# A streaming encoder block on 8 cores: part of the output projection and its LayerNorm moved into the attention of the last head

## The chip, the cores and the metric

The program runs on 8 cores of one Trainium2 chip, the same program on each, with no traffic between them. A core has a matrix engine (TensorE, PE in the rows), a vector engine (VectorE, DVE), an activation engine (ScalarE, ACT), a general one (GpSimd, POOL), a queue engine that here only starts transfers (SyncE, SP), and 16 DMA engines shared by all transfers. The metric is the device time of the slowest core in microseconds (us). A difference under about 0.5% can't be told from none.

## The reference

The block computes attention, a convolution branch, a gate between the two, an output projection with a LayerNorm, and a squared-ReLU MLP with another LayerNorm.

```python
a = p[:, :, 0] - lam * p[:, :, 1]                       # two softmaxes per head, 8 heads
att = rms_norm(att, subln_g[l]) * (1.0 - lam_init)
...
g = jax.nn.sigmoid(gates + b_gate[l])
g_att, g_conv = jnp.split(g, 2, axis=-1)
mixed = jnp.einsum('bsd,de->bse', g_att * att + g_conv * conv, w_out[l])
h = layer_norm(DEEPNORM_ALPHA * h + mixed, ln1_g[l], ln1_b[l])
ff = jnp.square(jax.nn.relu(jnp.einsum('bsd,df->bsf', h, w_ff1[l])))
ff = jnp.einsum('bsf,fd->bsd', ff, w_ff2[l])
h = layer_norm(DEEPNORM_ALPHA * h + ff, ln2_g[l], ln2_b[l])
```

Batch 4, sequence 4096, width 1024, 8 heads, MLP width 4096. Two cores share a sequence: each owns 16 blocks of 128 queries (2048 tokens).

## The kernel before

**Stages.** First the convolution branch; then eight heads of attention, one after another; then the output projection and the MLP, in four groups of 512 tokens. Each engine has one instruction stream in a fixed order, and waits on semaphores.

**Heads and slots.** The attention of a head is cut into 72 batches of at most four key blocks (`make_batches`). Query block j has 2j+2 key blocks, so its batches are one for j=0 and 1, two for j=2 and 3, up to eight for j=14 and 15. One batch is a slot. PE goes through slots in pairs: the score matmuls (L820) of the next pair, then the pieces of other work planned for this pair, then the value matmuls (L839) of this pair. ACT does one exponential per slot (L1029); two score buffers exist, so PE is at most one pair ahead. DVE masks the last batch of each query block, and normalizes a block one to three slots after its last batch.

**Units in slots.** `make_slots` plans the other work: units of 8 matmuls each (L796, L800), cut into two halves of 4, each half put at a slot. A `proj` unit projects queries, keys and values of the next head. A `gate` unit (128 gate channels for 512 tokens) serves the gated merge of a head. The units take PSUM banks 6 and 7 in turn, so a unit waits until the unit two before it has been taken out of its bank. In heads 1 to 6 the gate units are those of the head before. The last head (h=7) has no next head to project; it has 8 gate units of head 6 (`("gate", h - 1, i)`) and 8 of its own.

**Gate, merge, transpose.** ACT takes a gate unit out of its bank with a tanh (`sigmoid`, L1046) into the buffers sA and sC, in stream order between the exponentials. For heads 0 to 6 there is one pair of buffers, so the tanh of the third unit waits for the first merge (`s_merge`). The merge (`merge`, L1321 to L1324, three DVE passes, two slots after its second unit) needs the transposed attention attT of that head for 512 tokens, and waits for it (`d_att`). attT is made by a DMA transpose of the whole head (`turn_att`, L421) that SP starts once the last query block of the head is normalized, some two slots into the next head; the four merges of a head all wait for that one transfer. The last head's transposes are four, one per 512 tokens, and its gates have eight buffers (`sl`).

**Loads at the start of the last head.** GpSimd starts the gate weights of head 6 (`wg`, L501, 512 KB) and the output projection's weights (`Wout`, L642, 2 MB) at slot 0; SP starts the transpose of head 6, the LayerNorm rows and three MLP weight tiles behind one another.

**Behind the last head.** `mix(tg)` projects 512 tokens: 64 matmuls (L862), two PSUM banks per 128 tokens. DVE adds the residual (`res1`, L1385, from the loaded `xo`), takes the statistics and normalizes (`stats1`, `normalize1`); ACT does the square root in between (`std`) and the bfloat16 copy (`cast`), SP transposes that copy into h1T (`turn_h1`). `ff1(tg)` is the MLP's first product (32 groups of 8 matmuls, L906), `ff2` its second. The order on PE is mix(0), mix(1), ff1(0), ff2(0), ff1(1), mix(2), ff2(1), ff1(2), mix(3), ff2(2), ff1(3), ff2(3).

## Time and profile before

| what | value |
|---|---|
| time, median of 3 runs | 1784.65 us (1778.8 to 1788.94) |
| profiled execution, span of the slowest core (6) | 1785.7 us, all that is shown of its own time |
| spans of the 8 cores in it | 1761.2 to 1785.7 us |
| PE busy over the span | 1652.8 us, 93% |
| DVE, ACT, POOL busy | 53%, 46%, 25% |
| chain that ended last, share of PE | 79% |

The profile names an instruction by its line and by the tiles it writes and reads (out<-in); buffer numbers are left out. A row of a timeline stands for one or several like instructions in a row; a bracket at its end is the idle time of the engine before it and what ended that time. A matmul's duration in a row overlaps the next one's, so the cost of a group is read as the distance between the starts of two rows.

### The profile page before, as it was taken

The page shows a single profiled execution, that of the slowest core. Times are in us where ns is not written, and L with a number is a line of the kernel's source. Part 1 is how long each engine was busy: PE and PEld are TensorE (multiplying, and loading weights), DVE is VectorE, ACT ScalarE, POOL GpSimd, SP SyncE. Part 2 cuts the span into 40 slices and gives each one's busy share as a digit, 9 for nine tenths or more (in the row PEclk, how much of TensorE's full clock was granted, in tenths as well). Part 3 has the DMA queues.
Part 4 walks back from the last instruction along what each step waited for, and adds up shares of the span by engine and source line. Part 5 has one row for each costly group of instructions (what it writes and reads, how often), then busy time and mean ns, then how long its engine had stood idle before and what let it go on. Part 6 is the DMA issues. An engine that isn't in the chain of part 4 may idle for free.

```text
span 1785.7 us, 42584 instructions; the slowest of 8 cores (1761.2 to 1785.7 us)
## 1 busy us (share of the span) xinstructions
PE 1652.8 (93%) x15584; PEld 1038.8 (58%) x15584; DVE 939.2 (53%) x2465; ACT 825.8 (46%) x946; POOL 453.2 (25%) x961
## 2 busy tenths in 40 slices
PE   3799987989999999999999999979799999999997
PEld 1466665447777677667777777656344444444443
DVE  4536235736465655656556565543662265373534
ACT  2111121467777677667777777768332131131220
POOL 2123125734343433434334343311100000000000
PEclk9877898999999999999999999999999999999999
DMA  9645479111342432425325121191445556454541
GB/s 141 105 102 119 105 142 158 28 28 37 67 73 41 77 58 43 85 34 85 60 41 85 20 34 20 14 195 23 136 151 162 169 195 181 158 198 143 188 165 71
DMA packets 156298, 175.74 MB, mean 98 GB/s; under 512 B 120256, under 2 KB 133952, under 8 KB 147264
## 3 DMA queue, kind: packets, MB, share of 16 engines
q1 hardware_dynamic: 131520, 109.34, 23.6%
q0 software_dynamic: 24576, 63.68, 18.8%
q8 instruction: 130, 2.13, 0.5%
q14 instruction: 72, 0.59, 0.1%
HBM read 181.10 MB, written 34.60 MB: 121 GB/s over the span
## 4 chain that ended last, share of the span: by engine, by line
PE 79%; DVE 6%; issue 5%; DMA 5%; ACT 3%; POOL 1%; DVEq 0%; ACTq 0%; SPq 0%; POOLq 0%
PE P L796 14%; PE P L906 12%; PE P L839 12%; PE P L937 11%; PE P L820 8%; PE P L703 7%; PE P L800 7%; ACT PT L1029 2%; PE P L765 2%; PE P L862 2%; PE P L718 2%; PE P L926 2%; DMA xo_bf<-xoT 1%; DMA ud<-ust 1%; DMA U<-ud 1%
## 5 line engine op out<-in xcount | busy, mean ns | idle before, releaser
L1029 ACT ACTIVATE PT<-P,cst 128x1024 bf16<-128x1024 f32 (+1 forms) x576 | 581.4, 1063 | 216.3 <-PE P L820 212.2
L839 PE MATMUL P<-VX,PT 128*128 128x129 bf16 x4352 | 309.1, 222 | 17.1 <-DVE PT L1288 7.3
L839 PEld LDWEIGHTS P<-VX,PT 128*128 128x128 bf16 x4352 | 279.7, 98 | 51.9 <-issue 22.5
L820 PE MATMUL P<-KQ 64*128 64x128 bf16 x4352 | 191.9, 219 | 21.6 <-ACT PT L1029 13.7
L1278 DVE CAST VX<-P 128x128 bf16<-128x128 f32 x256 | 74.5, 291 | 248.7 <-PE P L796 245.8
L796 PE MATMUL P<-wqkv,xo_bf 128*128 128x384 bf16 x1024 | 199.2, 330 | 4.5 <-DVE rb L1282 4.3
L1084 ACT ACTIVATE hr<-P,cst 128x512 f32<-128x512 f32 x128 | 85.9, 684 | 206.4 <-PE P L906 206.4
L598 POOL TENSOR_TENSOR kq<-ra,rb 128x64 bf16<-128x64 f32 (+1 forms) x256 | 112.7, 440 | 265.4 <-DVE rb L1282 265.1
L820 PEld LDWEIGHTS P<-KQ 64*128 64x128 bf16 x4352 | 131.4, 94 | 64.7 <-issue 29.6
L703 PE MATMUL P<-xo_bf,wgl 128*128 128x512 bf16 x512 | 130.1, 419 | 26.2 <-DMA xo_bf<-xoT 26.2
L796 PE MATMUL P<-wqkv,xn 128*128 128x256 bf16 x1024 | 144.2, 277 | 9.0 <-DVE rb L1282 4.8
L906 PE MATMUL P<-h1T,W 128*128 128x512 bf16 x608 | 132.5, 379 | 0.0
L796 PEld LDWEIGHTS P<-wqkv,xo_bf 128*128 128x128 bf16 x1024 | 92.0, 99 | 68.4 <-issue 10.4
L800 PE MATMUL P<-xo_bf,wg 128*128 128x512 bf16 x512 | 126.0, 385 | 1.0 <-DVE rb L1282 0.4
L1424 DVE TENSOR_TENSOR hidT<-hr 128x512 bf16<-128x512 f32 x128 | 85.6, 690 | 68.2 <-ACT hr L1084 68.1
L937 PE MATMUL P<-W,hidT 128*128 128x512 bf16 x544 | 118.6, 379 | 1.2 <-ACT hr L1084 1.2
L666 POOL DMA_DIRECT2D y<-h x16 | 8.6, 534 | 423.1 <-DVE h L1375 423.1
L796 PEld LDWEIGHTS P<-wqkv,xn 128*128 128x128 bf16 x1024 | 90.8, 98 | 40.0 <-issue 10.4
L964 ACT ACTIVATE sgb<-P,pv 128x512 f32<-128x512 f32 (+1 forms) x48 | 29.6, 616 | 181.1 <-PE P L703 181.1
L1411 DVE SCALAR_TENSOR_TENSOR h<-h,P 128x512 f32<-128x512 f32 x32 | 20.1, 683 | 170.2 <-PE P L937 161.9
L599 POOL TENSOR_TENSOR kq<-rb,ra 128x64 bf16<-128x64 f32 (+1 forms) x256 | 109.5, 428 | 0.0
L703 PEld LDWEIGHTS P<-xo_bf,wgl 128*128 128x128 bf16 x512 | 53.4, 106 | 95.3 <-issue 75.6
(130 smaller groups left out, 2072.0 us busy)
## 6 DMA issues: line engine op xcount, KB each, us to landing
W<-wfb SPq DMA_DIRECT2D x39, 1024.0 KB, 4.9
Wb<-wfb SPq DMA_DIRECT2D x25, 1024.0 KB, 4.8
wfb<-w_ff POOLq DMA_DIRECT2D x16, 1024.0 KB, 9.0
xo<-xown POOLq DMA_DIRECT2D x16, 512.0 KB, 4.2
y<-h POOLq DMA_DIRECT2D x16, 512.0 KB, 3.0
wqkv<-w_qkv POOLq DMA_DIRECT2D x8, 768.0 KB, 7.8
ud<-ust SPq DMA_DIRECT2D x16, 320.0 KB, 4.7
U<-ud SPq DMA_DIRECT2D x16, 320.0 KB, 3.7
```

What stands on the lines that cost most here:

```text
L598: po.tensor_tensor(out=QK[:, :, 0, :], in0=RA[:, cs, 0, :], in1=RB[:, cs, 1, :], op=ALU.subtract)
L599: po.tensor_tensor(out=QK[:, :, 1, :], in0=RB[:, cs, 0, :], in1=RA[:, cs, 1, :], op=ALU.add).then_inc(s["s_qk"], 1)
L703: mm = pe.matmul(bank, k.wgl[c % NG][:, kk, part * 128:(part + 1) * 128], rhs, start=(kk == 0), stop=(kk == KC - 1))
L796: mm = pe.matmul(P8[:, u.bank, c0:384], block_tokens(k, kk, u.i), k.wqkv[u.h % 2][:, kk, c0:384], start=(kk == 0), stop=(kk == KC - 1))
L800: mm = pe.matmul(P8[:, u.bank, :], k.wg[:, kk, part * 128:(part + 1) * 128], own_tokens(k, kk, u.i // 2), start=(kk == 0), stop=(kk == KC ...
L820: mm = pe.matmul(P8[:, 2 * b.buf + c, i * 128:(i + 1) * 128], KQ[64 * c:64 * c + 64, key_block(sl), :], KQ[64 * c:64 * c + 64, 3 * b.j + 1 ...
L839: mm = pe.matmul(P8[:, 4 + b.jj % 2, c * 129:(c + 1) * 129], pt[:, c, i * 128:(i + 1) * 128], k.VX[b.h % 2][:, sl, 0:129], start=(b.first ...
L906: mm = pe.matmul(P8[:, f % 4, :], k.W[q % NW][:, c, (f % 4) * 128:(f % 4 + 1) * 128], k.h1T[:, c, :], start=(c == 0), stop=(c == KC - 1))
L937: mm = pe.matmul(P8[:, 4 * hf + tbl, :], k.hidT[:, 8 * g8 + fl, tbl * 128:(tbl + 1) * 128], k.W[q % NW][:, fl, :], start=(g8 == 0 and fl = ...
L1029: ac.activation(out=k.PT[b.n % NP][:, :, 0:n], in_=P8[:, 2 * b.buf:2 * b.buf + 2, 0:n], func=AF.Exp, bias=cst[:, 0:1], scale=0.125).then_i ...
L1084: ac.activation(out=k.hr[f % 4][:, :], in_=P8[:, f % 4, :], func=AF.Relu, bias=cst[:, 0:1], scale=1.0).then_inc(s["s_relu"], 1)
L1424: ve.tensor_tensor(out=k.hidT[:, f, :], in0=hr, in1=hr, op=ALU.mult).then_inc(s["s_hid"], 1)
```

## The change

All eight units of head 6's gates move from slots 16 to 33 of the last head to slots 3 to 13. The last head's own gates stand at other slots from 21 on. Eight new units of a third kind, `mix`, project the first 512 tokens (formerly mix(0)) in slots 28 to 51, through banks 6 and 7. Their residual add, statistics and normalization stand in DVE's slots, the inverse root of the variance is taken on GpSimd with a power (no square root on ACT, no reciprocal on DVE for these four), and the copy for the transpose stands in ACT's slots, six slots after the projection. The last merge of the last head stands behind the fourth tile of ff1(0). mix(1) stands behind ff1(0). The last head's gates use sA and sC, and the `sl` buffers are gone. GpSimd starts two `xo` loads (512 KB each) right behind Wout. One MLP weight tile fewer is loaded early, and the last head's transposes wait only for the merges whose columns they overwrite.

```diff
         if h == H - 1:
-            at += [(16 + 2.5 * i, "gate", h - 1, i) for i in range(8)]
-            at += [(46 + 3.2 * i, "gate", h, i) for i in range(8)]
+            at += [(3 + 1.5 * i, "gate", h - 1, i) for i in range(8)]
+            at += [(x, "gate", h, i) for i, x in enumerate((21, 23.5, 38, 40.5, 53, 56, 62, 65))]
+            at += [(x, "mix", 0, i) for i, x in enumerate((28, 30.5, 33, 35.5, 43, 45.5, 48, 50.5))]
...
     def turn_att(h, lo, hi):
...
-            sp.wait_ge(s["s_merge"], 4 * h)
+            sp.wait_ge(s["s_merge"], 4 * (h - 1) + hi // 4)
...
-    for q in range(3):
+    for q in range(2):
         load_w(q)
-    for tg in range(4):
-        turn_att(H - 1, 4 * tg, 4 * tg + 4)
+    turn_att(H - 1, 0, 4)
+    turn_att(H - 1, 4, 8)
+    turn_h1(0)
+    turn_h1(1)
+    turn_att(H - 1, 8, 12)
+    turn_h1(2)
+    turn_h1(3)
+    turn_att(H - 1, 12, 16)
     sp.wait_ge(s["s_pv"], k.batches_to[H])
-    for q in range(3, NW):
+    for q in range(2, 4):
         load_w(q)
-    for tb in range(4):
-        turn_h1(tb)
+    sp.wait_ge(s["s_merge"], 4 * H)
+    load_w(4)
...
                 po.dma_start(out=k.Wout[:, :, :], in_=k.w_out[:, :].rearrange("(k p) n -> p k n", p=128)).then_inc(s["d_wout"], 16)
-        if b.h == H - 1 and i == 38:
+                po.wait_ge(s["s_qk"], NB * H)
+                for tb in range(2):
+                    load_xo(tb)
+        if b.h == H - 1 and i == 16:
             po.wait_ge(s["s_gate"], 8 * b.h)
             load_wg(k, b.h)
...
+    def inverse(tb):
+        mv = k.bmv[tb % 2]
+        po.wait_ge(s["s_var"], tb + 1)
+        mark(po.tensor_scalar(out=mv[:, 2:3], in0=mv[:, 1:2], scalar1=1.0, scalar2=LN_EPS, op0=ALU.mult, op1=ALU.add))
+        po.tensor_tensor(out=mv[:, 3:4], in0=mv[:, 2:3], in1=cst[:, 3:4], op=ALU.pow).then_inc(s["s_std"], 1)
...
+            elif u.kind == "mix":
+                tb, hf = u.i // 2, u.i % 2
+                mm = pe.matmul(P8[:, u.bank, :], k.cm[:, kk, tb * 128:(tb + 1) * 128],
+                               k.Wout[:, kk, hf * 512:(hf + 1) * 512], start=(kk == 0), stop=(kk == KC - 1))
...
-    mix(0)
...
-    mix(1)
     for tg in range(4):
         ff1(tg)
-        if 0 < tg < 3:
+        if tg < 3:
             mix(tg + 1)
...
-        if u.h < H - 1:
-            dst = k.sC if part else k.sA
-            if u.index >= 2:
-                ac.wait_ge(s["s_merge"], u.index // 2)
-        else:
-            dst = k.sl[u.i]
...
+        dst = k.sC if part else k.sA
+        if u.index >= 2:
+            ac.wait_ge(s["s_merge"], u.index // 2)
...
+        while waiting and waiting[0][0] <= n:
+            cast(waiting.pop(0)[1])
+        waiting += [(n + 6, u.i // 2) for u in slots[n].done("mix") + slots[n + 1].done("mix") if u.i % 2]
...
+        for u in slot.done("mix"):
+            res1(u.i // 2, u.i % 2)
+            if u.i % 2:
+                stats1(u.i // 2)
+                rows.append((n + 2, u.i // 2))
+        while rows and rows[0][0] <= n:
+            normalize1(rows.pop(0)[1])
...
+            if tg == 0 and f == 3:
+                merge(*ready.pop(0)[1])
```

**PE at the start of the last head.** In both pieces PT is the exponentials, VX the values, KQ keys and queries, wg the gate weights; scores and values carry other line numbers after the change. Before, nothing but attention stands here:

```order
L820 MATMUL P<-KQ_122 128x128 x16
L839 MATMUL P<-VX_123,PT_125 128x129 x8
L839 MATMUL P<-VX_123,PT_126 128x129 x4
L820 MATMUL P<-KQ_122 128x128 x16
L839 MATMUL P<-VX_123,PT_127 128x129 x8
L839 MATMUL P<-VX_123,PT_128 128x129 x8
L820 MATMUL P<-KQ_122 128x128 x12
L839 MATMUL P<-VX_123,PT_124 128x129 x8
L839 MATMUL P<-VX_123,PT_125 128x129 x8
L820 MATMUL P<-KQ_122 128x128 x16
L839 MATMUL P<-VX_123,PT_126 128x129 x4
L839 MATMUL P<-VX_123,PT_127 128x129 x8
```

After the change, gate units of head 6 stand in every pair:

```order
L844 MATMUL P<-KQ_114 128x128 x16
L824 MATMUL P<-xo_bf,wg 128x512 x8
L863 MATMUL P<-VX_115,PT_119 128x129 x8
L863 MATMUL P<-VX_115,PT_120 128x129 x8
L844 MATMUL P<-KQ_114 128x128 x12
L824 MATMUL P<-xo_bf,wg 128x512 x12
L863 MATMUL P<-VX_115,PT_116 128x129 x8
L863 MATMUL P<-VX_115,PT_117 128x129 x8
L844 MATMUL P<-KQ_114 128x128 x16
L824 MATMUL P<-xo_bf,wg 128x512 x12
L863 MATMUL P<-VX_115,PT_118 128x129 x4
L863 MATMUL P<-VX_115,PT_119 128x129 x8
```

The first gate unit of head 6 stood behind the scores of slots 18 and 19; it now stands behind those of slots 4 and 5. The second piece ends with the pair of slots 8 and 9: its 12 matmuls are the second half of unit 3 and all of unit 4, ahead of the values of slots 8 and 9.

**ACT in the same slots.** Rows L1029 (L1046 after the change) are exponentials, one per slot, and the rows that write sA or sC are the tanh of gate units (L1056 after the change). Before the change the first of these came behind the exponentials of slots 18 and 19. After it, from the exponential of slot 5:

```order
L1046 ACTIVATE PT_120<-P,cst 128x1024
L1056 ACTIVATE sA<-P,pvh 128x512
L1046 ACTIVATE PT_116<-P,cst 128x1024
L1046 ACTIVATE PT_117<-P,cst 128x1024
L1056 ACTIVATE sC<-P,pvh 128x512
L1046 ACTIVATE PT_118<-P,cst 128x2x256
L1046 ACTIVATE PT_119<-P,cst 128x1024
L1056 ACTIVATE sA<-P,pvh 128x512
L1046 ACTIVATE PT_120<-P,cst 128x1024
L1046 ACTIVATE PT_116<-P,cst 128x1024
L1056 ACTIVATE sC<-P,pvh 128x512
L1056 ACTIVATE sA<-P,pvh 128x512
```

The third tanh (the second row that writes sA) stands behind the exponentials of slots 8 and 9, and everything behind it, from the exponential of slot 10 on, waits with it.

**PE behind the last head.** Before:

```order
L800 MATMUL P<-xo_bf,wg 128x512 x4
L839 MATMUL P<-VX_123,PT_128 128x129 x8
L839 MATMUL P<-VX_123,PT_124 128x129 x8
L862 MATMUL P<-Wout,cm 128x512 x128
L906 MATMUL P<-h1T,W_149 128x512 x32
L906 MATMUL P<-h1T,W_150 128x512 x32
```

After, from the last values to the second product of the first group:

```order
L863 MATMUL P<-VX_115,PT_119 128x129 x8
L863 MATMUL P<-VX_115,PT_120 128x129 x8
L863 MATMUL P<-VX_115,PT_116 128x129 x8
L924 MATMUL P<-h1T,W_141 128x512 x32
L924 MATMUL P<-h1T,W_142 128x512 x32
L924 MATMUL P<-h1T,Wb_153 128x512 x32
L924 MATMUL P<-h1T,Wb_154 128x512 x32
L924 MATMUL P<-h1T,Wc 128x512 x32
L924 MATMUL P<-h1T,W_141 128x512 x32
L924 MATMUL P<-h1T,W_142 128x512 x32
L924 MATMUL P<-h1T,Wb_153 128x512 x32
L881 MATMUL P<-Wout,cm 128x512 x64
L955 MATMUL P<-Wb_154,hidT 128x512 x32
```

128 matmuls that stood ahead of the first product (h1T is its input, hidT its output) are gone from there; 64 stand behind it.

## Rows read from the trace of the kernel before

**Rows 1.** Windows of core 6: from:to length, busy of each engine (instructions), clock, DMA share, GB/s
```profile
1157.10:1188.60 31.50, 21.16 (x303) 15.41 (x300) 15.22 (x69) 21.03 (x22) 9.71 (x22) 0.95 1.12 146
...
1199.00:1211.00 12.00, 12.00 (x142) 7.86 (x142) 6.83 (x19) 10.14 (x12) 2.61 (x4) 1.00 0.23 81
...
1188.60:1259.70 71.10, 67.76 (x893) 47.11 (x894) 28.03 (x79) 59.13 (x64) 7.48 (x16) 0.98 0.30 75
1259.70:1303.50 43.80, 32.49 (x128) 13.44 (x129) 28.87 (x49) 6.64 (x9) 5.55 (x11) 0.88 0.60 171
1303.50:1785.70 482.20, 470.21 (x2178) 212.65 (x2175) 227.20 (x345) 105.01 (x168) 12.27 (x23) 0.99 0.48 162
```

**Rows 2.** Timeline of PE behind the last head: start, us, engine, line, operation, count [idle, releaser]
```profile
1259.68 7.07 PE L862 MATMUL P<-Wout,cm 128*128 128x512 bf16 x32
1272.79 13.31 PE L862 MATMUL P<-Wout,cm 128*128 128x512 bf16 x48 [6.04 <-DVE h L1385]
...
1294.98 8.75 PE L862 MATMUL P<-Wout,cm 128*128 128x512 bf16 x32 [4.57 <-DVE h L1385]
1303.57 20.88 PE L906 MATMUL P<-h1T,W 128*128 128x512 bf16 x96
...
1360.19 13.97 PE L937 MATMUL P<-Wb,hidT 128*128 128x512 bf16 x64 [1.20 <-ACT hr L1084]
```

**Rows 3.** Timeline of PE around the third projection
```profile
1470.69 13.98 PE L862 MATMUL P<-Wout,cm 128*128 128x512 bf16 x64
1484.50 7.07 PE L937 MATMUL P<-Wb,hidT 128*128 128x512 bf16 x32
```

**Rows 4.** Timeline of GpSimd as the last head begins
```profile
1158.47 0.91 POOL L642 DMA_DIRECT2D Wout<-w_out  x1
```

**Rows 5.** Timeline of the SyncE queue, the seventh head's transpose
```profile
1162.35 20.26 SPq L421 DMA_TRANSPOSE attT<-att  x1
```

**Rows 6.** DMA issues of 1155 to 1200 us: kilobytes, us from issue to landing
```profile
Wout<-w_out POOLq DMA_DIRECT2D x1, 2048.0 KB, 27.2
...
wg<-w_gate POOLq DMA_DIRECT2D x1, 512.0 KB, 5.7
...
attT<-att SPq DMA_TRANSPOSE x1, 26.1
```

**Rows 7.** DMA issues of the whole execution, one line
```profile
xo<-xown POOLq DMA_DIRECT2D x16, 512.0 KB, 4.2
```

**Rows 8.** Timeline of DVE at the seventh head's first merge
```profile
1188.63 0.69 DVE L1321 SCALAR_TENSOR_TENSOR sA<-sA,attT 128x512 f32<-128x512 f32 x1 [1.08 <-DMA attT<-att]
...
1190.03 0.69 DVE L1324 TENSOR_TENSOR cm<-sA,sC 128x512 bf16<-128x512 f32 x1
```

**Rows 9.** Timeline of PE in the last head at full clock
```profile
1201.01 1.10 PE L839 MATMUL P<-VX,PT 128*128 128x129 bf16 x16
1202.04 0.64 PE L820 MATMUL P<-KQ 64*128 64x128 bf16 x16
1202.61 1.90 PE L800 MATMUL P<-xo_bf,wg 128*128 128x512 bf16 x8
1204.35 1.10 PE L839 MATMUL P<-VX,PT 128*128 128x129 bf16 x16
```

**Rows 10.** Timeline of ACT in the last head
```profile
1201.76 0.69 ACT L1046 ACTIVATE sA<-P,pvh 128x512 f32<-128x512 f32 x1 [0.39 <-DVE cm L1324]
...
1211.80 6.35 ACT L1029 ACTIVATE PT<-P,cst 128x1024 bf16<-128x1024 f32 x6 [1.09 <-PE P L820]
```

**Rows 11.** DMA issues of 1215 to 1230 us, the last head's gate weights
```profile
wg<-w_gate POOLq DMA_DIRECT2D x1, 512.0 KB, 6.8
```

**Rows 12.** Timeline of PE on core 0, after an idle of 7.57 us
```profile
1164.69 1.03 PE L820 MATMUL P<-KQ 64*128 64x128 bf16 x12 [7.57 <-issue]
...
1168.99 0.52 PE L820 MATMUL P<-KQ 64*128 64x128 bf16 x12
```

**Rows 13.** Timeline of DVE, one pass of a LayerNorm
```profile
1277.86 1.27 DVE L1373 SCALAR_TENSOR_TENSOR h<-h,bmv,pr 128x1024 f32<-128x1024 f32 x1
```

More of the change, by code:

```diff
@@ L654, in program_pool @@
             rope(u)
+        while spread_ready and spread_ready[0][0] <= n:
+            tb = spread_ready.pop(0)[1]
+            inverse(tb)
+            load_xo(tb + 2)
+        spread_ready += [(n + 1, u.i // 2) for u in slot.done("mix") if u.i % 2]
         prev = b if b.last else None
     root(prev)
-    def load_xo(tb):
-        if tb >= 2:
-            po.wait_ge(s["s_res1"], 2 * (tb - 1))
-        po.dma_start(out=k.xo[tb % 2][:, :], in_=k.xown[tb * 128:(tb + 1) * 128, :]).then_inc(s["d_xo%d" % (tb % 2)], 16)
     def store(tb):
@@ L1090, in program_act @@
             relu(tg, f)
-            if f % 6 == 2 and f // 6 < 4:
-                std(ln_place(2, 4 * (tg - 1) + f // 6) if tg else ln_place(1, 4 + f // 6))
-        if tg == 0:
-            for tb in range(4, 8):
-                cast(tb)
-        elif tg < 3:
+            if tg and f % 6 == 2 and f // 6 < 4:
+                std(ln_place(2, 4 * (tg - 1) + f // 6))
+        if tg < 3:
             ln1(tg + 1)
@@ L1107, in program_dve @@
     own = Chain(ve, s["s_dve"])
+    mix_bank = {u.i: u.bank for u in units if u.kind == "mix"}
     def tables():
@@ L1347, in program_dve @@
             merge(*ready.pop(0)[1])
-        ready += [(n + 2, (u.h, u.i // 2)) for u in slot.done("gate") if u.i % 2]
+        ready += [(n + 2 if u.index < 8 * H - 1 else len(slots), (u.h, u.i // 2)) for u in slot.done("gate") if u.i % 2]
         if n + 2 < len(slots) and slots[n + 2].b.last:
             mask(slots[n + 2].b)
+        for u in slot.done("mix"):
[5 more added lines that the diff above has]
+            normalize1(rows.pop(0)[1])
     difference(diff)
```

170 lines of the change are left out of this document (84 added, 86 removed).

## The prediction

> **What bounds the kernel now.** I read the spans of the cores first: core 6 ends last, and all my sums are made on it. The windows by stage come next [rows 1]. From 1303.5 us, where the MLP begins, PE is busy 470.2 of 482.2 us at clock 0.99: a PE bound, where nothing is to be won. Between 1259.7 (last values of the last head) and 1303.5 it is busy 32.5 of 43.8 us at clock 0.88. The timeline of PE shows why [rows 2]: it projects 1024 tokens with gaps of 6.04 and 4.57 us and one smaller, released by DVE's residual add, and parts of it are slow (48 matmuls in 13.31 us, where 64 take 13.81 later, [rows 3]). Here LayerNorm latency bounds. The last head has two halves: for 31.5 us PE is busy 21.2 us, then for 71.1 us it is busy 67.8 us [rows 1]. The first half has room, and the change fills it. What else happens there decides the case.
>
> At 1158.47 GpSimd starts Wout, 2 MB [rows 4]. At 1162.35 SP starts the transpose of head 6 [rows 5]; it lands 26.1 us later, at 1188.45, and Wout at 1158.47 + 27.2 = 1185.7 [rows 6]. The first merge of head 6 starts at 1188.63, released by that transfer after a DVE wait of 1.08 us [rows 8]. So before the change the merge arrives nearly together with its data: that early half is free of gate units because they sit at slot 16 and later.
>
> **The change part by part.**
>
> *Behind the last head.* The whole stretch of 43.8 us goes [rows 1]. Of its 128 matmuls, 64 return behind ff1(0), at the price of mix(2), which stands in the same place of the second group and costs 1484.50 - 1470.69 = 13.8 us without a gap [rows 3]. They cover the 1.2 us that PE waits at the head of ff2(0) [rows 2]. ff1(0) needs h1T of the first 512 tokens, cast six slots after their projection and so ready by about slot 60, and two early weight tiles; the third is asked for at the end of the head and needed 14 us later. I cost these at nothing. Sum: -43.8 + 13.8 - 1.2 = **-31.2 us**.
>
> *Head 6's gates at slots 3 to 13.* Their tanh outputs go to the single pair sA, sC. The tanh of unit 2 stands in ACT's order behind the exponentials of slots 8 and 9 and waits for the first merge, which waits for the transpose. Behind it on ACT stand all further exponentials; on PE unit 4 waits for bank 6, and behind unit 4 the values of slot 8. So ACT, PE and DVE all stop near slot 9 until the transpose is in. Nothing that I see brings it sooner: its issue follows the end of head 6, and Wout is still ahead of it. Units 0 to 3 before the stop, and the first unit's wait for wg (5.7 us to landing, [rows 6]), are covered by it.
>
> The merge starts at 1188.63, to which I add 2.8 us: the transpose landed 2.8 us after Wout, a tail that it ran without Wout beside it; two xo loads now follow Wout at once, and sharing halves the tail's rate. Bounds: 0 (they don't matter) and 8.4 us (it comes in behind both, 4.2 us each, [rows 7]). The merge takes 1190.03 + 0.69 - 1188.63 = 2.1 us [rows 8], the tanh 0.7 [rows 10], and 0.1 for the hand-over. PE resumes at 1188.6 + 2.8 + 2.1 + 0.8 = 1194.3.
>
> *What PE then has left.* The head has 272 key blocks with two score and two value matmuls each. 42 blocks are scored and 28 valued, so 460 and 488 matmuls remain, with 20 units (4 of head 6, 8 gates, 8 mix). At full clock 16 values cost 1.03 us, 16 scores 0.57, a unit 1.74 (distances of starts, [rows 9]): 31.4 + 16.4 + 34.8 = 82.6 us.
>
> *What is lost beside it.* The same count for the kernel before, from the scores of slots 22 and 23 (the last 12 of which start with the merge) on, gives 380 scores, 400 values, 14 units: 13.5 + 25.8 + 24.4 = 63.7 us of work, in 71.1 us. So 7.2 us were lost to low clock, to waits for ACT (six exponentials take 6.35 us, that is 2.12 a pair, [rows 10], against 1.60 of scores and values) and small gaps. I take the same 7.2: five pairs without a piece, a restart from a stop, much as before. That restart can be read on core 0 [rows 12]: after 7.57 us of idle, 12 scores, 4 gate matmuls and 16 values took 1168.99 - 1164.69 = 4.3 us instead of 0.43 + 0.87 + 1.03 = 2.3. The Trainium skill (TensorE: Matmul & The Clock Gate, Part 1) says that the array's clock is at its lower level by default and activity releases it; by that rule too a restart is slow, whatever the reason for the stop, and the trace agrees with about 2 us.
> New are two waits. The tanh of units 3 and 4 stand together, the second waits for the second merge: 2.1 us. And the last head's gate weights, started only when head 6's units are done (slot 17), land 6.8 us later [rows 11], while unit 0 at slot 21 comes after one group of values, one pair bound by ACT and one of scores, 1.03 + 2.12 + 0.57 = 3.7 us: a wait of 3.1 us. Together 7.2 + 2.1 + 3.1 = 12.4. Bounds: below, 3 us, since a dense stretch such as 1199 to 1211 has PE busy 12.00 of 12.00 us at clock 1.00 [rows 1] and only the restart is certain; above, 12.4 plus DVE's lateness, a rival below.
>
> The residual adds and LayerNorm of four token blocks come into DVE's slots, about 5.3 us each (two passes of 1.27 for the normalization, [rows 13], as much again for adds and statistics), 21 us in all. DVE was busy 28 of 71 us there [rows 1]. Slots 28 to 53 take PE 13 x 1.6 + 10 x 1.74 = 38 us, DVE some 15 for the rest, so 36 of 38: hidden if it is never late. The root on GpSimd, the casts on ACT (one pass of 128x1024 each, about an exponential's 1.06 us, on an engine that has 2.12 us of work in a pair of 2.5 to 3.3) cost nothing while two to six slots lie between.
>
> End of the last head: 1194.3 + 82.6 + 12.4 = 1289.3, against 1259.7: **+29.6 us**. Net -31.2 + 29.6 = -1.6 us, so a span of 1784.1 for 1785.7. The span is all that is shown of the profiled execution; it lies 1.1 us above the median of the runs. From 1784.65 I get **1783 us**: no change that can be measured.
>
> **Rivals.**
>
> 1. *The stop does not come about.* If the transpose landed by slot 8 or so, the head would grow only by the eight new units (13.9 us) less the idle they fill (10.3 us of the first half, [rows 1]), plus the two new waits of 3.1 and, at most, the 2.1: about +6, net -25, time 1759. Without Wout beside it such a transfer is quick. But Wout is still started first. 8%.
>
> 2. *The stop comes, the rest runs clean.* No added delay by xo, gate weights in time, merges never late, losses 5 us: end at 1188.6 + 2.9 + 82.6 + 5 = 1279.1, +19.4, net -11.8, time 1773. For it: dense windows without idle. Against it: every wait computed above is by order, not by chance. 20%.
>
> 3. *The transfer is later.* It comes in behind both xo loads, +5.6 us on mine: 1788.6. The Trainium skill (DMA: Bandwidth & Descriptors, Queues, rings and completion order) says that a DMA engine changes between queues per packet; small transpose packets beside large ones would then get the small share, which is this rival. For it in the rows: 26.1 us beside Wout [rows 6]. Against: it came in only 2.8 us after it, so it had kept pace. 12%.
>
> 4. *DVE becomes the bound of slots 28 to 53* and this is the slower side. In-order waits (for GpSimd's root, for the next projection) add to 36 of 38 us. If each of four blocks holds the masks and bank releases by its statistics and normalization, about 4.2 us, that is +16.8: net +15, time 1800. It is slower by over 0.5% from 2.6 us a block on. For it: the small reserve. Against: PE's masks are two slots ahead and banks two units ahead. 13%.
>
> **How the numbers follow.** The forecast holds 45%, the rivals 8, 20, 12 and 13, 2 are left for others. 0.5% is 8.9 us; what is smaller can't be told from none. Faster by more: rival 1 and most of rival 2 with the forecast's tail, 25%. Slower by more: rival 4 and a little of rival 3, 15%. Within: 60%. The range leaves out rival 1 and the far part of rival 4: 1768 to 1795. The forecast's own terms alone (0 to 8.4 for 2.8, 3 to 12.4 for 12.4) give 1771 to 1789.
>
> **What would show it.** In the profile after: the seventh head's transpose still issued some 4 us after Wout and landing 25 to 32 us later; a DVE idle of over 12 us before its first merge, released by that transfer; an idle of about 15 us on ACT ahead of the third tanh, released by the merge, and on PE at the same time, with clock about 0.5 behind it; PE waiting some 3 us ahead of the last head's first gate unit; the first MLP product following the last values without a gap; mix(1) behind it in 13.8 us. Wrong if ACT's wait is under 5 us (then rival 1), if the last head ends before 1280 on core 6 (rival 2), or if PE waits for DVE between slots 28 and 53 by more than 5 us (rival 4).

## The result, and the profile after

| | kernel before | changed kernel |
|---|---|---|
| time, median of 20 runs | 1785.81 us | 1795.51 us |
| ratio to the kernel before | | 1.0071, 95% interval 1.0044 to 1.0097 |
| span of the slowest core in the profiled execution | 1785.7 us (core 6) | 1785.1 us (core 3) |
| spans of the 8 cores | 1761.2 to 1785.7 us | 1767.7 to 1785.1 us |
| GpSimd's issue of head 6's gate weights to the first MLP product, mean of 8 cores | 141.3 us | 139.1 us |
| first MLP product to the end | 482.1 us | 494.5 us |

The change makes the kernel slower, by 0.7% or some 13 us; forecast was 1.6 us faster, and the median lies just above the upper end of the range, 1795. Medians hold executions that something disturbed and ratios don't, so a ratio is not the quotient of the medians.

The two profiled executions have equal spans, 1785.7 and 1785.1 us. They can't be compared: in the one of before, cores 6 and 7 issued head 6's gate weights at 1157.8 and 1163.5 us, the other six cores between 1133 and 1147, and after the change all eight between 1134 and 1152. Why these two were late isn't shown. The last two lines of the table start every core at the same instruction and take that away. I call the first of them **the part**; it is the measure of all that follows. The part and what is behind it make 623.4 us before and 633.6 after: +10.2 us.

Windows of the slowest core after the change: from:to length, busy time of each engine (instructions), clock, DMA share, GB/s. The first runs from 0.5 us ahead of GpSimd's first DMA of the last head (0.7 us ahead of it in [rows 1]) to the first merge of head 6, the second from there to the first MLP product; the next five divide the second; the last is the rest.

```profile
1146.40:1178.07 31.67, 14.38 (x147) 8.22 (x144) 8.02 (x36) 8.89 (x10) 7.25 (x16) 0.81 1.14 162
1178.07:1290.57 112.50, 96.57 (x1109) 63.88 (x1110) 56.09 (x138) 74.92 (x80) 14.85 (x35) 0.87 0.23 71
1178.07:1190.00 11.93, 8.46 (x60) 4.83 (x60) 6.18 (x17) 3.96 (x6) 1.04 (x2) 0.65 0.78 320
1190.00:1205.00 15.00, 12.11 (x144) 7.65 (x144) 6.19 (x20) 11.20 (x14) 2.11 (x5) 0.89 0.07 11
1205.00:1225.00 20.00, 15.11 (x153) 9.31 (x152) 7.13 (x22) 11.60 (x13) 1.47 (x4) 0.81 0.13 27
1225.00:1262.00 37.00, 36.00 (x442) 24.13 (x440) 25.24 (x55) 26.77 (x28) 6.89 (x17) 0.97 0.22 62
1262.00:1290.57 28.57, 24.90 (x313) 17.96 (x314) 11.35 (x28) 21.39 (x23) 3.34 (x8) 0.88 0.16 38
1290.57:1785.10 494.53, 483.78 (x2243) 219.01 (x2240) 236.30 (x362) 107.48 (x169) 14.66 (x28) 1.00 0.52 166
```

The five busy times are those of PE's matmuls, PE's weight loads, VectorE, ScalarE and GpSimd.

Against [rows 1]: before, the first half of the last head had PE busy 21.2 of 31.5 us; now, with four gate units more, it is busy 14.4 of 31.7. The second half ran at clock 0.98 before; now of the five windows one comes near, at 0.97. The last window is 12.3 us longer than before's, which is mix(1), now behind ff1(0).

The queues, and what waited for them. GpSimd, then SyncE's queue, VectorE and ScalarE of the same core (start, us, engine, line, operation, count, and in brackets the idle time ahead and what ended it):

```profile
1146.90 0.63 POOL L505 DMA_DIRECT2D wg<-w_gate  x1
1147.53 0.91 POOL L657 DMA_DIRECT2D Wout<-w_out  x1
1148.44 1.09 POOL L621 DMA_DIRECT2D xo<-xown  x2
...
1151.39 22.28 SPq L419 DMA_TRANSPOSE attT<-att  x1
...
1178.07 0.69 DVE L1336 SCALAR_TENSOR_TENSOR sA<-sA,attT 128x512 f32<-128x512 f32 x1 [15.59 <-DMA attT<-att]
...
1180.31 0.69 ACT L1056 ACTIVATE sA<-P,pvh 128x512 f32<-128x512 f32 x1 [18.02 <-DVE cm L1339]
...
1189.32 0.69 ACT L1056 ACTIVATE sA<-P,pvh 128x512 f32<-128x512 f32 x1 [5.73 <-DVE cm L1339]
...
1269.32 1.04 ACT L1071 CAST h1b<-h 128x1024 bf16<-128x1024 f32 x1 [1.92 <-DVE h L1363]
```

This is the stop of the forecast: where VectorE had waited 1.08 us for the transpose [rows 8] it waits 15.59, and ScalarE 18.02 behind it. The later rows are two further waits of ScalarE. What they do on PE, same core:

```profile
1181.14 3.57 PE L824 MATMUL P<-xo_bf,wg 128*128 128x512 bf16 x8 [15.30 <-ACT sA L1056]
1184.51 1.50 PE L863 MATMUL P<-VX,PT 128*128 128x129 bf16 x12
...
1191.15 0.41 PE L844 MATMUL P<-KQ 64*128 64x128 bf16 x8 [1.55 <-ACT PT L1046]
1192.16 0.29 PE L844 MATMUL P<-KQ 64*128 64x128 bf16 x4 [0.59 <-ACT PT L1046]
1192.38 4.39 PE L824 MATMUL P<-xo_bf,wg 128*128 128x512 bf16 x12
...
1207.99 1.86 PE L824 MATMUL P<-xo_bf,wg 128*128 128x512 bf16 x4 [1.95 <-DMA wg<-w_gate]
1209.65 1.94 PE L863 MATMUL P<-VX,PT 128*128 128x129 bf16 x16
...
1223.07 2.63 PE L820 MATMUL P<-Wout,cm 128*128 128x512 bf16 x8 [1.43 <-DVE cm L1339]
...
1271.52 0.41 PE L844 MATMUL P<-KQ 64*128 64x128 bf16 x8 [2.23 <-ACT PT L1046]
...
1273.08 1.89 PE L824 MATMUL P<-xo_bf,wg 128*128 128x512 bf16 x4
1274.76 1.94 PE L863 MATMUL P<-VX,PT 128*128 128x129 bf16 x16
...
1290.57 13.97 PE L924 MATMUL P<-h1T,W 128*128 128x512 bf16 x64
...
1345.82 13.98 PE L881 MATMUL P<-Wout,cm 128*128 128x512 bf16 x64
```

After the stop come four waits, of 1.55, 1.95, 1.43 and 2.23 us. The reader is to see the rows behind each: 8 unit matmuls take 3.57 or 2.63 us where [rows 9] has 1.90, 16 value matmuls 1.94 where it has 1.10. The waits are short; what follows them runs at or near half the pace. Windows of the same core (columns as above, the clock third from the end) show the granted clock behind the second and the fourth wait, and in the stretch between the third and the fourth:

```profile
1207.99:1211.50 3.51, 3.51 (x20) 2.22 (x20) 0.35 (x1) 0.00 (x0) 0.74 (x2) 0.50 0.18 37
1273.08:1279.00 5.92, 5.92 (x50) 4.32 (x48) 1.98 (x3) 3.60 (x5) 0.00 (x0) 0.53 0.01 3
1229.00:1260.00 31.00, 30.38 (x374) 19.97 (x372) 21.73 (x44) 24.03 (x26) 6.70 (x15) 1.00 0.26 72
```

### The profile page after: what moved, and what is told of

Its sections match the earlier page's. It is cut to its first block, busy times and chain, and to the rows that moved or that the text cites. A ratio compares the mean times of both kernels' runs of the same rounds, so it can differ in the third digit from the quotient of the medians.

```text
span 1785.1 us, 42604 instructions; the slowest of 8 cores (1767.7 to 1785.1 us)
## 1 busy us (share of the span) xinstructions
PE 1635.4 (92%) x15584; PEld 1033.9 (58%) x15584; DVE 940.2 (53%) x2461; ACT 825.7 (46%) x942; POOL 455.1 (25%) x969
## 4 chain that ended last, share of the span: by engine, by line
PE 75%; DMA 9%; DVE 7%; issue 5%; ACT 3%; POOL 1%; DVEq 0%; SPq 0%; ACTq 0%; POOLq 0%
PE P L816 14%; PE P L924 12%; PE P L863 11%; PE P L955 11%; PE P L844 8%; PE P L824 6%; PE P L717 3%; PE P L779 2%; ACT PT L1046 2%; PE P L881 2%; DMA ud<-ust 2%; PE P L732 2%; PE P L944 2%; DMA attT<-att 1%; DMA zd<-cq 1%
## 5 line engine op out<-in xcount | busy, mean ns | idle before, releaser
L1046 ACT ACTIVATE PT<-P,cst 128x1024 bf16<-128x1024 f32 (+1 forms) x576 | 581.6, 1064 | 222.3 <-PE P L844 218.8
L824 PE MATMUL P<-xo_bf,wg 128*128 128x512 bf16 x512 | 130.4, 396 | 22.6 <-ACT sA L1056 15.3
L717 PE MATMUL P<-xo_bf,wgl 128*128 128x512 bf16 x512 | 114.6, 382 | 26.5 <-DMA xo_bf<-xoT 26.4
L609 POOL TENSOR_SCALAR rs<-rs 128x1 f32<-128x1 f32 x128 | 29.7, 232 | 307.1 <-DVE junk L1318 306.9
L717 PEld LDWEIGHTS P<-xo_bf,wgl 128*128 128x128 bf16 x512 | 49.8, 99 | 84.4 <-issue 28.6
L924 PE MATMUL P<-h1T,Wb 128*128 128x512 bf16 x448 | 98.0, 379 | 0.0
```

What stands on the lines that cost most here:

```text
L717: mm = pe.matmul(bank, k.wgl[c % NG][:, kk, part * 128:(part + 1) * 128], rhs, start=(kk == 0), stop=(kk == KC - 1))
L824: mm = pe.matmul(P8[:, u.bank, :], k.wg[:, kk, part * 128:(part + 1) * 128], own_tokens(k, kk, u.i // 2), start=(kk == 0), stop=(kk == KC ...
L924: mm = pe.matmul(P8[:, f % 4, :], k.W[q % NW][:, c, (f % 4) * 128:(f % 4 + 1) * 128], k.h1T[:, c, :], start=(c == 0), stop=(c == KC - 1))
L1046: ac.activation(out=k.PT[b.n % NP][:, :, 0:n], in_=P8[:, 2 * b.buf:2 * b.buf + 2, 0:n], func=AF.Exp, bias=cst[:, 0:1], scale=0.125).then_i ...
```

## The experiments

The table stands first, the cases behind it. The diffs are shortened and partly put in words. Of g2_fill_after only the ratio is used, of the others also the part on each of the eight cores.

| kernel | ratio to before | interval | part, us | with the rest, us |
|---|---|---|---|---|
| before | 1 | | 141.3 | 623.4 |
| changed | 1.0071 | 1.0044 to 1.0097 | 139.1 | 633.6 |
| e1_wout_slot6 | 0.9977 | 0.9959 to 0.9995 | 125.0 | 619.4 |
| e2_before_early_gates | 1.0106 | 1.0081 to 1.0131 | 159.2 | 641.4 |
| e3_gates_late | 1.0008 | 0.9992 to 1.0024 | 132.2 | 626.6 |
| e4_fill_stop | 1.0066 | 1.0040 to 1.0092 | 140.7 | 635.2 |
| f1_xo_slot6 | 1.0054 | 1.0031 to 1.0077 | 140.5 | 634.8 |
| f2_fill_waits | 0.9938 | 0.9914 to 0.9961 | 120.5 | 614.8 |
| e5_both | 0.9949 | 0.9929 to 0.9969 | 121.7 | 616.0 |
| f4_spread | 0.9921 | 0.9893 to 0.9948 | 117.5 | 611.9 |
| g1_order | 0.9867 | 0.9845 to 0.9889 | 107.9 | 602.3 |
| g2_fill_after | 1.0013 | 0.9996 to 1.0030 | | |
| g3_before_wout6 | 0.9978 | 0.9959 to 0.9998 | 137.3 | 619.5 |
| h1_wout_back | 0.9949 | 0.9913 to 0.9986 | 124.6 | 619.0 |

**Is the stop Wout's doing?** e1_wout_slot6:

```diff
         if b.h == H - 1:                        # slot 0
             load_wg(k, b.h - 1)
-            po.dma_start(out=k.Wout ...)
-            load_xo(0); load_xo(1)
+        if b.h == H - 1 and i == 6:
+            po.dma_start(out=k.Wout ...)
+            load_xo(0); load_xo(1)
```

> The changed kernel with one thing moved: GpSimd starts Wout and the two xo loads at slot 6 of the last head instead of slot 0, so behind the transpose of head 6. Theory 1 (the stop on head 6's transpose, made long by Wout beside it, is the cost): the transpose lands within 8 us of its issue, DVE's wait before the first merge is under 3 us instead of 15.6, PE's 15.3 us of idle before unit 4 is gone, time 14 to 20 us below the changed kernel, about 1777, that is a ratio to before of 0.99 to 0.997. Theory 2 (the extra cost lies in the clock that falls at short waits after slot 10): the idle goes, but the half clock stretches stay, gain under 10 us, ratio 1.00 or over. Rival 3 (the transpose is slow by itself): it lands 20 us or more after issue and nothing is gained.

The stop is gone on all cores and the part 14.1 us shorter; the ratio, 0.9977, lies just outside the 0.99 to 0.997 of theory 1. On core 3 the transpose lands 5.4 us behind its issue, where the changed kernel's took 26.5. SyncE's queue, core 3 of that kernel, with the row that is 22.28 us long above (the row is the time on the queue, not the time to landing):

```profile
1139.09 3.40 SPq L419 DMA_TRANSPOSE attT<-att  x1
```

**Are the early gates alone enough for a stop?** e2_before_early_gates, from the kernel before:

```diff
-            at += [(16 + 2.5 * i, "gate", h - 1, i) for i in range(8)]
+            at += [(3 + 1.5 * i, "gate", h - 1, i) for i in range(8)]
```

> The kernel before with one part of the change alone: head 6's eight gate units at slots 3 + 1.5 i instead of 16 + 2.5 i. Everything else, the projections behind the last head too, as before. Theory 1: the same stop of about 15 us, the last head ends at transpose landing + 2.9 + 68.7 us of work + 9 to 20 of losses, 10 to 20 us later than before, ratio 1.006 to 1.011. Rival (early gates cost nothing, the loss comes from projection and LayerNorm in the slots): ratio 1.000 within 0.2%.

The part grows by 17.9 us, and VectorE of core 5, the slowest, shows why:

```profile
1180.06 0.69 DVE L1321 SCALAR_TENSOR_TENSOR sA<-sA,attT 128x512 f32<-128x512 f32 x1 [14.56 <-DMA attT<-att]
```

So this part of the change costs 18 us by itself. The changed kernel is 7.8 us better than this one (641.4 to 633.6): what is moved from behind the last head does pay, but less than it could, as the fillings below show.

**Later gates, Wout where it is.** e3_gates_late:

```diff
-            at += [(3 + 1.5 * i, "gate", h - 1, i) ...]
-            at += ... "gate", h: (21, 23.5, 38, 40.5, 53, 56, 62, 65)
-            at += ... "mix", 0: (28, 30.5, 33, 35.5, 43, 45.5, 48, 50.5)
+            at += [(13 + 1.5 * i, "gate", h - 1, i) ...]
+            at += ... "gate", h: (29, 31, 42, 44, 55, 57, 62, 65)
+            at += ... "mix", 0: (34, 36, 38, 40, 46, 48, 50, 52)
-        if b.h == H - 1 and i == 16:            # last head's gate weights
+        if b.h == H - 1 and i == 24:
```

> The changed kernel with another table of places: head 6's gates at slots 13 + 1.5 i, its own gates at 29, 31, 42, 44, 55, 57, 62, 65, projection at 34, 36, 38, 40, 46, 48, 50, 52, the last gate weights asked for at slot 24. Wout stays at slot 0. Theory 1: the third tanh now comes near slot 18, when the transpose lands or a few us before it, so the idle is under 5 us, and time is 10 to 18 us below the changed kernel (ratio to before 0.990 to 0.998). Theory 2: PE is bound for longer in one piece and keeps its clock, which adds some us to that. Rival (the slots have no room, DVE is late): as slow as the changed kernel, 1.005 or over.

VectorE still waits 5.6 to 12.0 us for the transpose. With the cover of ten slots' work the stop is shorter, not gone, and the kernel comes out even with the one before. Theory 1 had said under 5 us and 0.990 to 0.998, the rival 1.005 or over; the ratio fell between them.

**Does the clock behind the stop matter?** e4_fill_stop puts matmuls whose result nobody reads into it:

```diff
         for u, half in slots[n].pieces + slots[n + 1].pieces:
+            if u.kind == "gate" and u.h == H - 2 and u.i == 4 and half == 0:
+                for x in range(120):
+                    pe.matmul(P8[:, 4 + slots[n].b.jj % 2, 258:512], ...)
             unit(u, half)
```

> The changed kernel with 120 matmuls of 254 columns, into unused columns of a value bank, ahead of unit 4 of head 6, that is in the stop: about 13 us of work at full clock, its result is used nowhere. Both theories: PE's idle there falls from 15.3 to a few us. Theory 2 (the clock after a stop costs): the first matmuls behind it run at full clock, the 8 of unit 4 in 1.9 us instead of 3.57, and the kernel is 2 to 3 us faster than the changed kernel though it has more work. If the clock of that place does not matter: no difference. If the filling is too long for cores with a short stop (8 us on core 4): those end 4 to 6 us later, without being the slowest.

The 2 to 3 us did not come: 1.0066 against 1.0071. Unit 4 ran at full pace, and yet the part was no shorter. Core 2, behind the filling and behind the next wait:

```profile
1180.26 1.67 PE L824 MATMUL P<-xo_bf,wg 128*128 128x512 bf16 x7 [1.13 <-ACT sA L1060]
...
1188.16 0.62 PE L844 MATMUL P<-KQ 64*128 64x128 bf16 x8 [2.19 <-ACT PT L1050]
...
1189.90 4.90 PE L824 MATMUL P<-xo_bf,wg 128*128 128x512 bf16 x11 [0.33 <-ACT sC L1060]
```

The 11 unit matmuls take more here than the 12 of the changed kernel (4.39 us): what the filling had saved was lost again. The later waits had to be filled too: f2_fill_waits does it on top of e1_wout_slot6, where no stop is in the way.

```diff
+    def busy(b, count):                         # 254 columns each, into unused columns
+        ...
     for n in range(0, len(slots), 2):
+        busy(slots[n].b, {12: 17, 58: 17}.get(slot of the last head, 0))
         scores(slots[n + 2].b); scores(slots[n + 3].b)
         for u, half in slots[n].pieces + slots[n + 1].pieces:
+            if half == 0:                       # head 6's first gate, own first gate, first product
+                busy(slots[n].b, {("gate",6,0): 36, ("gate",7,0): 16, ("mix",0,0): 10}.get(..., 0))
             unit(u, half)
```

> Wout and the xo rows at slot 6, as in e1_wout_slot6 (ratio to before 0.9977, no stop left), plus 96 matmuls of 254 columns whose result nobody reads, put where TensorE waits in the last head: 36 ahead of the first gate unit (it waited 4.4 to 6.2 us for its weights), 17 ahead of the scores behind the second merge (2.2 us), 16 ahead of the first own gate unit (2.1), 10 ahead of the first product of the output projection (1.4 to 1.6), 17 ahead of the scores behind the fourth cast (2.2). Only these are added. Theory A (a wait of 1.5 to 2.2 us costs more than its length, since the matmuls behind it run at half the clock: in e1_wout_slot6 the units and values behind the five waits took some 8 us more than the same groups elsewhere): the work behind the waits runs at 1.90 us for eight, the time falls by 5 to 9 us, ratio to before 0.993 to 0.995. Theory B (only the waits cost, the lower clock is a reading of the record): no gain, or a loss of up to 2 us, ratio 0.9975 to 0.999.

Ninety-six matmuls more and a shorter kernel: 0.9938 against 0.9977, the part 4.5 us shorter. The intervals of the two ratios just touch, the parts of the eight cores hardly do (118.8 to 122.2 us against 122.1 to 126.9). PE of core 3 in e1_wout_slot6, its window over the part, and rows behind waits:

```profile
1134.58:1261.44 126.86, 108.00 (x1252) 71.26 (x1253) 63.40 (x172) 83.70 (x90) 22.10 (x50) 0.91 0.43 103
...
1141.13 3.57 PE L825 MATMUL P<-xo_bf,wg 128*128 128x512 bf16 x8 [4.40 <-DMA wg<-w_gate]
...
1163.28 0.41 PE L845 MATMUL P<-KQ 64*128 64x128 bf16 x8 [2.19 <-ACT PT L1047]
1164.29 0.40 PE L845 MATMUL P<-KQ 64*128 64x128 bf16 x4 [0.60 <-ACT PT L1047]
1164.62 4.02 PE L825 MATMUL P<-xo_bf,wg 128*128 128x512 bf16 x12
```

And the same of f2_fill_waits, core 0:

```profile
1153.72:1275.90 122.18, 110.58 (x1348) 76.15 (x1349) 63.42 (x172) 83.34 (x90) 22.15 (x50) 0.99 0.47 107
...
1161.22 1.89 PE L825 MATMUL P<-xo_bf,wg 128*128 128x512 bf16 x8 [1.00 <-DMA wg<-w_gate]
...
1180.85 0.41 PE L845 MATMUL P<-KQ 64*128 64x128 bf16 x8 [0.36 <-ACT PT L1057]
1181.86 0.29 PE L845 MATMUL P<-KQ 64*128 64x128 bf16 x4 [0.60 <-ACT PT L1057]
1182.08 2.76 PE L825 MATMUL P<-xo_bf,wg 128*128 128x512 bf16 x12
```

The clock over the part goes from 0.91 to 0.99, the 12 unit matmuls from 4.02 to 2.76 us. The filling is of fixed size, and on core 3 a wait was left behind the first of it; there the eight matmuls ran slow as before:

```profile
1162.74 3.51 PE L825 MATMUL P<-xo_bf,wg 128*128 128x512 bf16 x8 [2.12 <-DMA wg<-w_gate]
```

One can add up the slow time of the part: each row's duration less that of the same number of like matmuls at full clock. Mean of the eight cores, it is 9.8 us in the changed kernel, 10.6 in e4_fill_stop, 8.4 in e1_wout_slot6 and 2.0 in f2_fill_waits. These are estimates from the rows of PE.

Then the same filling for the changed kernel itself, g2_fill_after: 120 in the stop and 13, 14, 9 and 17 in the four waits, same code.

> The changed kernel with Wout where it is (slot 0) and matmuls of 254 columns whose result nobody reads in its waits: 120 in the stop for attT, 13 ahead of the scores behind the second merge, 14 ahead of the first own gate unit, 9 ahead of the first product, 17 ahead of the scores behind the fourth cast. e4_fill_stop, with the 120 alone, gained nothing (1.0066 against 1.0071): behind it the clock fell again at the second merge's wait. f2_fill_waits gained 4.5 us of the last head from such filling without the stop. Theory A (about 11 to 14 of the 26.8 us lost in the last head are matmuls at the lower clock, behind the stop and four waits): 5 to 9 us less than the changed kernel, ratio to before 1.002 to 1.005; the stop of 14 to 17 us stays. Theory B (not the clock but the engines beside it bound the last head once the stop has made TensorE late): no gain, 1.006 to 1.008.

1.0013 against 1.0071, and the intervals don't meet: 0.58% of 1785.81, some 10 us, came back although the transfer that makes the stop was left as it was. The two intervals together leave 5 to 16 us for it (an estimate). Together with e4_fill_stop it says more than by itself: filling the stop alone is worth nothing that can be measured, filling it and the waits behind it is. No rows of g2_fill_after show the clock; that it is the clock rests on the rows of f2_fill_waits.

**Do the xo rows hold the transpose back?** f1_xo_slot6 moves `load_xo(0); load_xo(1)` alone to slot 6.

> The changed kernel with one move: the two xo rows (1 MB together) are issued at slot 6 of the last head, Wout stays at its first slot. The prediction gave the xo rows 2.8 us of the transpose's delay, as 1 MB of the 3 MB in front of it. Theory A (Wout alone holds the transpose back; the landings counted from Wout's issue were 24.7 to 31.9 us before and 24.6 to 31.5 after, so the rows are worth nothing there): VectorE's wait for attT stays at 14 to 17 us and the time at that of the changed kernel, ratio to the kernel before 1.004 to 1.010. Theory B (the rows hold it back with their share): the wait falls by about 2.8 us or more, and the ratio to 1.005 or less.

VectorE waits 12.6 to 18.3 us for the transpose (8.4 to 15.7 in the changed kernel), the part, 140.5 us, is no shorter than the changed kernel's. The rows delay nothing that can be seen; that the ratio lies slightly lower is within the intervals.

**One wait removed for real.** e5_both gives the last head's gate weights their own buffer:

```diff
-        if b.h == H - 1 and i == 16:
-            po.wait_ge(s["s_gate"], 8 * b.h)
-            load_wg(k, b.h)
+        if b.h == H - 1 and i == 10:            # into k.wg7, over att16_0
+            po.wait_ge(s["d_att"], 16 * (H - 1))
+            load_wg(k, b.h)
```

> As e1_wout_slot6 (Wout and the xo rows at slot 6), plus a second buffer for the last head's gate weights, over the first normalised-head tile, loaded from slot 10 instead of slot 16. In e1_wout_slot6 the first own gate unit waited 2.1 us for them, and the scores and values behind it ran slow for about 1.4 us more. Theory A: this wait goes and nothing takes its place: 2 to 3.5 us less, ratio to before 0.9957 to 0.9966. Theory B (ScalarE's exponentials bound these slots anyway: before the wait it was already behind, at 0.6 us per batch): the ratio stays at 0.997 to 0.998.

3.3 us less in the part, for a wait of 2.1 us; the ratio of 0.9949 lies a little below theory A.

**All of them.** f4_spread, from e5_both:

```diff
-            (3 + 1.5 * i, "gate", h - 1, i)
-            "gate", h: (21, 23.5, 38, 40.5, 53, 56, 62, 65)
-            "mix", 0: (28, 30.5, 33, 35.5, 43, 45.5, 48, 50.5)
+            (7 + 2 * i, "gate", h - 1, i)
+            "gate", h: (24, 26, 39, 41, 53, 56, 62, 65)
+            "mix", 0: (31, 33, 35, 37, 44, 46, 48, 50.5)
-        waiting += [(n + 6, u.i // 2) ...]      # casts
+        waiting += [(n + 8, u.i // 2) ...]
```

> As e5_both, with other places: head 6's gate units at slots 7, 9, ... 21 (were 3, 4.5, ... 13.5), own gate units 24, 26, 39, 41, then as before, products at 31, 33, 35, 37, 44, 46, 48, 50.5 (were 28 to 50.5), and each cast on ScalarE two slots later. This takes away what made TensorE wait in e1_wout_slot6: 4.4 to 6.2 us for the first gate weights, 2.2 us behind the second merge, 2.1 for the last head's gate weights, 1.5 ahead of the first product, 2.2 behind the fourth cast. Theory A (these five waits and the lower clock behind them are the loss of the last head, the changed kernel's as well): 12 to 20 us less than e1_wout_slot6, ratio to before 0.986 to 0.991. Theory B (the last head is bound by ScalarE's 2.1 us per two batches and VectorE's merges, and the waits come back elsewhere): less than 6 us, ratio 0.994 or more.

Between the two theories: 7.5 us less in the part than e1_wout_slot6, where one said 12 to 20 and the other under 6. The cores tell why. Without the first wait PE reached slot 6 sooner, 7.5 us behind the issue of head 6's gate weights instead of 14. So Wout is issued 3.0 us behind the transpose and ahead of the last head's gate weights. On most cores the transpose was through its queue in time; on core 0 it was not, VectorE waited 5.2 us for it, and PE 3.94 us for the gate weights. The part is 112.9 us on core 1 and 123.0 on core 0. g1_order puts Wout behind those weights:

```diff
-        if b.h == H - 1 and i == 6:
-            po.dma_start(out=k.Wout ...); load_xo(0); load_xo(1)
         if b.h == H - 1 and i == 10:
             po.wait_ge(s["d_att"], 16 * (H - 1))
             load_wg(k, b.h)
+            po.dma_start(out=k.Wout ...)
+        if b.h == H - 1 and i == 14:
+            load_xo(0); load_xo(1)
```

> As f4_spread (ratio 0.9921; from the issue of head 6's gate weights to the first MLP product 112.9 to 123.0 us, where e1_wout_slot6 took 125.0 on the mean), with another order on GpSimd's queue: at slot 10 the last head's gate weights, then Wout right behind them, the xo rows at slot 14. In f4_spread Wout (slot 6) went ahead of those weights; core 0 then waited 3.94 us for the weights, 3.31 for the first merge of the last head and its VectorE 5.2 us for attT. Theory A (these waits are Wout's place in the queue): they go, 3 to 6 us less than f4_spread, ratio to before 0.988 to 0.991, no core with a wait for attT. Theory B (Wout now lands too late for the first product at slot 31, or GpSimd's wait for attT holds up its roots): the ratio stays at 0.992 or is above it, with a wait for Wout ahead of the first product.

9.6 us less in the part once more, where theory A said 3 to 6, ratio 0.9867: faster than both kernels, 2.0% below the changed one. Core 4 of it: the two windows of the part, and on PE every wait of over 0.6 us in it.

```profile
1148.54:1180.00 31.46, 27.61 (x328) 18.33 (x328) 17.11 (x65) 22.49 (x26) 10.92 (x22) 0.95 0.96 211
1180.00:1258.92 78.92, 73.50 (x926) 49.51 (x925) 45.96 (x107) 60.46 (x65) 12.27 (x28) 0.98 0.36 82
...
1149.49 0.63 PE L865 MATMUL P<-VX,PT 128*128 128x129 bf16 x8 [1.28 <-DVE junk L1320]
...
1156.95 1.70 PE L826 MATMUL P<-xo_bf,wg 128*128 128x512 bf16 x4 [1.64 <-DMA wg<-w_gate]
...
1198.48 1.86 PE L822 MATMUL P<-Wout,cm 128*128 128x512 bf16 x4 [3.36 <-DVE cm L1341]
```

The first 31.5 us now hold 27.6 us of PE's work, where the changed kernel had 14.4 and the kernel before 21.2. What is left is mainly 3.36 us ahead of the first product, for the last head's first merge. The slow time, estimated as above, is down to 3.2 us on the mean of the cores.

**Is Wout's place or the spread places the gain?** h1_wout_back is g1_order with Wout and xo at slot 0 again and the gate weights at slot 16:

> As g1_order (ratio 0.9867, 107.9 us from the issue of head 6's gate weights to the first MLP product), but Wout and the xo rows are issued at slot 0 again, where the changed kernel has them, and the last head's gate weights at slot 16 into their own buffer. All places of gates, products and casts stay. Head 6's first pair of gates now stands at slots 7 and 9, so its merge is asked for 18 to 20 us after the issue of Wout; attT landed 24.6 to 31.5 us after it. Theory A (Wout's place decides by itself, whatever the spacing): VectorE waits 5 to 12 us for attT again, the part takes 12 to 20 us longer than in g1_order, ratio to before 0.994 to 0.998. Theory B (with evenly spread gates the late transpose is absorbed): no wait over 2 us for attT, ratio 0.987 to 0.990.

16.7 us of the part are lost again, and VectorE waits 12.8 to 17.5 us for the transpose, more than theory A's 5 to 12. Core 2:

```profile
1179.15 0.69 DVE L1337 SCALAR_TENSOR_TENSOR sA<-sA,attT 128x512 f32<-128x512 f32 x1 [16.90 <-DMA attT<-att]
```

Each of the two is worth about as much: from the changed kernel's 139.1 us, the places (with the second buffer) alone 124.6, Wout at slot 6 alone 125.0, both 107.9, there with Wout at slot 10 behind the gate weights. With Wout at slot 6 both gave 117.5 (f4_spread).

**Was the kernel before free of it?** g3_before_wout6 moves only Wout to slot 6 in the kernel before.

> The kernel before with one move: Wout is issued at slot 6 of the last head instead of slot 0. There VectorE waited 1.08 us for attT at head 6's first merge. Theory A (what e1_wout_slot6 gains belongs to the change, whose early gates need attT early; the kernel before never waited for it): ratio 0.998 to 1.001. Theory B (Wout's place was costing the kernel before as well): 0.996 or less, and then the changed kernel with Wout at slot 6 is no better than the kernel before so mended.

Between the two: the ratio of 0.9978 stands at the edge of A, but its interval ends below 1, and the part is 3.9 us shorter, so Wout's place did cost the kernel before something, less than B said. In the kernel before cores 0, 1 and 3 waited 7.15, 3.27 and 4.99 us for the transpose; core 6, on which the expectation rests, only 1.08 [rows 8]. And e1_wout_slot6 (0.9977) is no better than this: with the stop gone, the change as such gives nothing yet. It pays once its short waits are gone too: g1_order is 1.1% below.

## Why the prediction was wrong

- **The stop came as forecast.** The transpose was issued 3.9 us behind Wout and its merge began 26.7 us later (1178.07 - 1151.39); VectorE waited 15.59 us (over 12 was said), PE 15.30 (about 15), ScalarE 18.02 (about 15). From Wout's issue to the merge are 30.5 us, before the change 30.2. e2 shows that the early gates bring the stop, e1 and h1 that Wout's place makes it; on core 4 it was 8.07 us only.
- **The 2.8 us for the xo rows were about nothing.** The merge came as long after Wout's issue as before, and f1_xo_slot6 shows no shorter wait with the rows away. That sharing halves the rate of the transpose's tail, from which the 2.8 were worked out, no run shows. Rival 3, a later transfer, falls with it. This erred towards slower and hid part of the real miss.
- **The stretch behind the last head was right.** The first MLP product follows the last values without a gap, and mix(1) takes 1359.63 - 1345.82 = 13.8 us. The rest of the kernel grew by 12.3, forecast 12.6.
- **What failed is the term of 12.4 us, "I take the same 7.2 ... 2.1 + 3.1".** From PE's resumption at 1181.14 to 1290.57 are 109.4 us for the 82.6 us of work: 26.8 lost, 14.4 more than forecast. It divides by the windows. PE was idle 112.50 - 96.57 = 15.9 us, of which 3.1 stand ahead of 1181.14: 12.8. The other 14.0 are matmuls that ran slow. In the 7.2 of before (71.1 less 63.7 is really 7.4) 3.3 were idle (71.10 - 67.76, [rows 1]) and about 4 slow, so the forecast held some 8.5 idle and 4 slow. On core 3 the idle time was 4 us over, the slow time 10. Both figures of slow time are what is left over, with some overlap at the ends of rows in them; added up row by row they are 12.0 and 2.5, which leaves the difference as it is.
- **Core 3 is the worst of the eight.** From PE's resumption to the first MLP product the cores lost 19.8 to 26.8 us, 23.3 on the mean, by the rows 13.8 idle and 7.7 slow. So on a mean core 5 us each of idle and of slow time came on top of the forecast. From the issue of head 6's gate weights on, the forecast gives 1289.3 - 1157.84 = 131.5 us; the cores took 130.7 to 143.7.
- **The two waits of the forecast were sized well or too large, their cost was not.** The gate weights' wait was forecast 3.1 and measured 1.95, the second merge's 2.1 and measured 1.55 + 0.59. But each was priced at its own length. Only the one restart, inside the 7.2, had slow matmuls in its price, about 2 us, and that was near (3.57 for 1.90 on the eight unit matmuls, then 1.50 on twelve values that f2_fill_waits does in 0.87). I took the clock's fall for a matter of long stops only and let it recover once for all. It fell again at each of the four waits. f2_fill_waits shows that this is a cost, and g2_fill_after that it is one in the changed kernel.
- **Two waits weren't seen.** The first product waits 1.43 us for the last head's first merge, and the fourth cast waits 1.92 us for VectorE's normalization of the last of the four token blocks, with the exponentials queued behind it on ScalarE, so that PE waits 2.23. I had costed the casts at nothing "while two to six slots lie between". Behind the latter wait PE's rows are slow for about 6 us, from 1273.08 to 1279.
- **Rival 4, VectorE as the bound of slots 28 to 53, did not come.** PE is busy 36.00 of 37.00 us between 1225 and 1262, in the midst of those slots. The side to which it pointed was right, its reason was not. Rival 1 (no stop, 1759) is what e1_wout_slot6 makes true; its net of -25 us was not: -4.0 us were measured. Its own sum was short (13.9 - 10.3 + 3.1 + 2.1 is 8.8, not about 6), and f2_fill_waits and g1_order show where much of the rest lies, in the short waits: they come to -8.6 and -21.1 us.
- **The core.** Sums made on core 6 left out that other cores of the kernel before already paid up to 7.15 us for Wout's place. Core 6's part was also long before (145.7 us, mean 141.3) and went to 134.6 with the change, near the forecast on that core; there the stop was 9.96 us. The time is set by the slowest core, and that was another one.

What stays open: why the ratio of f1_xo_slot6 lies a little under the changed kernel's, which its intervals don't settle; how g2_fill_after divides over its five fillings; what the 5 us of idle time above the forecast on a mean core are made of, beyond the waits named; and what of f4_spread is due to each of its three edits, since only their sum was run.

## What to carry to other kernels

When a change moves work into an earlier stretch, look at which transfer the moved work needs and what was issued on another queue just ahead of it; a transfer that nobody waited for can become the bound, and moving a big one behind it by a few slots costs a line. Price a wait on TensorE at its length plus the slow matmuls behind it, for each wait anew. Look at the rows behind waits of 1.4 to 2.2 us too, not only behind long stops. Read a wait that is small on the slowest core on all the others before calling it free.
